# Eight quarters of projection placed among the sixteen groups of the sample indexer's scoring

## The edit

Eight points `As.g1`, `As.g3`, ... `As.g15` of one quarter each are put into `PLAN` ahead of `As.scores`. TensorE serves a quarter after the scores that are issued in each odd group's turn, ScalarE splits one after the copy of each odd group, and GpSimd splits up to `As.g5` and `As.g9` after its two gathers. SyncE's calls are as they were. The places of the points behind move with the sums; the places, as the list gives them:

| point | before | after |
|---|---|---|
| As.load | 34 | 34 |
| As.scores | 34 | 42 |
| As.idx | 94 | 102 |
| As.pt | 160 | 168 |
| Rs.normed | 198 | 206 |
| M.tiles | 202 | 206 |
| M3.out | 236 | 240 |
| Ms.num | 248 | 248 |
| in end | 248 | 248 |

```diff
-PLAN = [("in", 4), ("As.load", 6), ("As.scores", 0), ("As.idx", 60), ("A.load", 4)]
+PLAN = [("in", 4), ("As.load", 6)] + [(f"As.g{_g}", 1) for _g in range(1, 16, 2)] + [("As.scores", 0), ("As.idx", 60), ("A.load", 4)]
...
                 for x in (2, 3):
                     pool.wait_ge(pe_done, pe_at.at(L, f"As.t{4 * x - 5}"))
                     gather_kidx(L, x)
+                    cuts.upto(f"As.g{4 * x - 3}")
...
                     act.activation((vn, on)[g % 2][:, :], (pA, pB)[g % 2][:, :], ACT.Copy).then_inc(act_done, act_at.step(f"As.kt{g}"))
+                    if g % 2:
+                        cuts.upto(f"As.g{g}")
...
                     last.then_inc(pe_done, pe_at.step(f"As.t{g}"))
                     if g:
                         scores(g - 1)
+                    if g % 2:
+                        tiles.upto(f"As.g{g}")
                 scores(15)
```

## The computation

```python
def mixer_layer(h, pl, lw, pos, attend, st):
    c = split_cols(rmsnorm(h, g_norm) @ w_in)
    a_o = attend(heads(c['a_q'], A_HEADS), a_k, a_v, heads(c['a_iq'], IDX_HEADS), c['a_ik'], c['a_iw'])
...
    r_o, ret_s = retention(...)
    m_o, m_c, m_n, m_m = mlstm(...)
    g_o, gla_s = gla(...)
...
    h = h + mixed @ w_out
    h = h + jax.nn.sigmoid(h @ ple_gw) * (pl @ ple_w)

def indexer_select(qi, wi, ki, qpos, topk):
    s = jnp.einsum('bqhd,bld->bqhl', qi, ki) * (IDX_DIM ** -0.5)
    score = jnp.einsum('bqhl,bqh->bql', jax.nn.relu(s), wi) * (IDX_HEADS ** -0.5)
    score = jnp.where(vis, score, -jnp.inf)
    _, idx = lax.top_k(score, topk)
```

## The kernel as it stood

| | |
|---|---|
| median of 3 runs | 3315.58 us (3312.27 to 3321.07) |
| span of the profiled execution | 3309.6 us |
| PE busy | 2831.3 us, 86% |
| DVE busy | 1342.6 us, 41% |
| ACT busy | 954.6 us, 29% |
| POOL busy | 1093.5 us, 33% |
| PE's share of the chain that ended last | 75% (the projection matmuls of L1014: 59%) |

### One profiled run, no edit

How to read it: one execution, slowest core, us unless ns; L and a number is a source line. 1 busy time by engine, 2 the same in 40 slices (tenths; PEclk the granted TensorE clock), 3 DMA queues, 4 the chain that set the end, 5 groups by cost and what they waited for, 6 DMA issues and landing times.

```text
span 3309.6 us, 55543 instructions
## 1 busy us (share of the span) xinstructions
PE 2831.3 (86%) x21122; PEld 2695.1 (81%) x21122; DVE 1342.6 (41%) x2586; ACT 954.6 (29%) x1731; POOL 1093.5 (33%) x829
## 2 busy tenths in 40 slices
PE   4989878788978779999978997887889686998996
PEld 3989867777967779899978996877689576998996
DVE  4059345432333344333332781663032434431433
ACT  3212222212232243233332222221122323432431
POOL 2414312453321233244432342234333123232442
PEclk9979977899988779999987898898899788899998
DMA  3424421444431342333333344224536116232332
GB/s 140 118 59 113 157 62 51 135 144 145 137 128 51 90 139 68 101 93 92 92 104 92 85 116 138 58 74 146 172 93 204 47 52 175 62 98 87 90 91 87
DMA packets 179772, 346.25 MB, mean 105 GB/s; under 512 B 20928, under 2 KB 38096, under 8 KB 175104
## 3 DMA queue, kind: packets, MB, share of 16 engines
q1 hardware_dynamic: 155456, 285.44, 30.3%
q10 hardware_dynamic: 17856, 33.02, 2.7%
q0 software_dynamic: 6272, 25.17, 2.3%
HBM read 294.42 MB, written 49.14 MB: 104 GB/s over the span
## 4 chain that ended last, share of the span: by engine, by line
PE 75%; DVE 11%; ACT 4%; DMA 4%; issue 2%; SPq 2%; POOL 1%; DVEq 1%; ACTq 0%; POOLq 0%
PE gp L1014 59%; PE gp L1379 2%; DVE xl L1428 2%; PE pC L1221 2%; DMA raw<-in_w_in 1%; PE pC L1301 1%; PE pC L1323 1%; PE pC L1269 1%; DVE on L1452 1%; POOL sl L655 1%; PE pD L1094 1%; PE pA L1099 1%; PE pD L1096 1%; DVE sl L2006 1%; DMA m<-in_s_m 1%
## 5 line engine op out<-in xcount | busy, mean ns | idle before, releaser
L646 POOL TENSOR_TENSOR wl<-raw,wh 128x512 fp32r<-128x512 f32 x752 | 1023.9, 1366 | 2043.3 <-ACT wh L710 1999.0
L1014 PE MATMUL gp<-xh,wh 128*128 128x260 f32 x6016 | 1265.5, 293 | 123.6 <-POOL wl L646 66.0
L1014 PE MATMUL gp<-xl,wh 128*128 128x260 f32 x6016 | 1241.3, 289 | 0.0
L1014 PE MATMUL gp<-xh,wl 128*128 128x260 f32 x6016 | 1239.8, 289 | 0.0
L1014 PEld LDWEIGHTS gp<-xh,wh 128*128 128x128 f32 x6016 | 966.9, 196 | 136.6 <-issue 97.8
L1014 PEld LDWEIGHTS gp<-xl,wh 128*128 128x128 f32 x6016 | 960.8, 195 | 0.0
L1014 PEld LDWEIGHTS gp<-xh,wl 128*128 128x128 f32 x6016 | 957.6, 194 | 0.0
L710 ACT ACTIVATE wh<-raw 128x512 fp32r<-128x512 f32 x752 | 470.3, 631 | 1535.8 <-PE gp L1014 1447.9
L2035 DVE TENSOR_TENSOR ub<-ub,sl 128x520 f32<-128x520 f32 x32 | 32.5, 1014 | 223.8 <-ACT ub L990 223.8
L1813 DVE MAX8 sl<-sl 40x8 f32<-40x1025 f32 x64 | 78.2, 1221 | 19.6 <-DMA sl<-tmp_scores 8.4
L1815 DVE FIND_INDEX8 sl<-sl 40x8 uint32<-40x1025 f32 x64 | 77.5, 1211 | 0.0
(11 more groups left out here) (404 smaller groups left out, 2661.6 us busy)
## 6 DMA issues: line engine op xcount, KB each, us to landing
raw<-in_w_in SPq DMA_DIRECT2D x496, 256.0 KB, 3.1
raw<-in_w_out SPq DMA_DIRECT2D x128, 256.0 KB, 3.0
raw<-in_w_gate SPq DMA_DIRECT2D x128, 256.0 KB, 3.0
out_u<-ub ACTq DMA_DIRECT2D x124, 260.0 KB, 2.1
sl<-out_u SPq DMA_DIRECT2D x28, 1040.0 KB, 11.2
sl<-tmp_usr SPq DMA_DIRECT2D x24, 256.0 KB, 7.4
h<-in_x SPq DMA_DIRECT2D x4, 1040.0 KB, 8.0
tmp_mix<-sl SPq DMA_DIRECT2D x4, 1040.0 KB, 5.1
```

The lines of the kernel that those rows point to most:

```text
L646: pool.tensor_tensor(wl[s][:, :, :], raw[s][:, :, :], wh[s][:, :, :].bitcast(F32), ALU.subtract)\
L1014: last = pe.matmul(gp[q][:, j, 0:HALF], w[s][:, k, :], x[:, k0 + k, j, :], start=(start and k == 0 and w is wh and x is xh), stop=(stop an ...
```

## Measured

Faster: a run takes 1.3% less time than it did.

| | before | after |
|---|---|---|
| median | 3317.05 us (3312.27 to 3321.07, 4 runs) | 3270.26 us (3268.3 to 3277.97, 4 runs) |
| ratio | | 0.987 (95% interval 0.9854 to 0.9887) |
| profiled span | 3309.6 us | 3268.5 us |

Measured again on another chip, the ratio was 0.9891 (0.9863 to 0.992), 36 us.

A forecast was written before the change was run, and what follows sets the result against it. TensorE was taken to bound the kernel. Each of two layers pays 6 us in scoring and gets 17 back downstream: 2 x (6 - 17) = -22, hence 3293 us, 0.7% faster, range 3268 to 3326.

The forecast's parts named there:

- the price of the scoring stretch: Scoring groups: eight added quarters hold TensorE mostly at full clock, with some relapses to half clock; cost 6 us a layer.
- a pair of groups with a quarter at full clock: Scoring: 4.3 us for the pair, with a quarter 7.2 us, against 7.3 us now at half clock: free.
- The first place that lost quarters: M.tiles loses all four quarters; mLSTM loads issue once the mix store has landed, near 909 instead of 919.4: about 10 us.
- The second: Ms.num keeps eight of twelve quarters; VectorE's reduction sets the end, 5 us, and 2 more as the weight load goes.
- The stretch that keeps its sixty quarters: Directly behind the scoring stretch: it keeps its sixty quarters, so it gets no shorter.
- The way to the other side: Scoring: sparse groups pull the clock down, each quarter starts at half clock; 25 us a layer against 17, 3332 us; slower 0.15.

## Looking back

### Why the prediction was right, and where it was short

The forecast was 3293 us, 22 us faster; the kernel took 3270.26 us, and 43 us (0.987) and 36 us (0.9891) less than the kernel before in two comparisons. The direction and the mechanism were right; the sum was too small, above all in the price of the scoring stretch, and a small saving in the stretch behind it was left out.

**The main cause.** The eight quarters of each layer's projection are nearly free among the scoring groups, because their dense matmuls hold TensorE at full clock, and each covers one wait for VectorE. Before, the stretch was granted 0.55 of full speed and took 57.2 us (mean of four layers in two profiles); with eight quarters in it, 23 us of work, it is granted 0.94 to 0.97 and takes 60.6. Of a quarter's 3.07 us, by estimate, 1.7 are paid by the clock (a pair of groups without a quarter takes 7.34 us at half clock and would take 5.6 at full clock, twice the 2.82 of one group there) and 1.3 lie under the wait (5.6 + 3.07, less the 7.36 measured for a pair with a quarter). The eight quarters are gone from two later places where the chain ran through them, and the gain is what those gave back. With stand-in matmuls alone, of a quarter's shape and at the same points but with nothing moved, the kernel lost 5 us where 46 us of matmuls had been added; with the same quarters in a block behind the groups, at a clock of 0.55 and 0.54 in the groups, nothing was gained (ratio 1.0005); two at a time in every fourth group, at 0.68 and 0.77, they gained 13 us. The Trainium skill, "TensorE: Matmul & The Clock Gate", section "What's actually happening", says that a monitor of how busy TensorE has recently been sets its clock to one of two levels, 1.2 or 2.4 GHz. The traces agree on the levels: windows of 2 us inside these stretches read 0.50 or 1.00, and those between hold a change.

**The price of the stretch: the term that was mis-sized.** The prediction took 6 us a layer, "mostly full clock with some relapses". Measured, scoring grew by 3.4 us, and the sixty quarters behind it shrank by 1.5, since they start at full clock: 1.9 us. Its count of a pair of groups with a quarter at full clock, 7.2 us, was good (7.36). What was too high was its allowance for relapses, for which it gave no row: they came to three quarters of sixteen, at 4.6 us in place of 3.1. The relief of the sixty was left out of the sum.

**The first place that lost quarters** (M.tiles, ahead of the mLSTM's loads). The prediction had its four quarters leave the chain and the mLSTM loads go out behind the mix store, 10 us a layer. The stage fell from 72.0 to 59.9 us, 12.1 us: the loads went out 4.5 us behind the store, where about 6 had been allowed. The same store takes 4.4 us from issue to landing in the trace of the kernel before, so the 6 could have been read from there.

**The second** (Ms.num, in the mLSTM's sample part). It had VectorE's reduction set the end in place of the last four of twelve quarters, 7 us. The stage fell by 7.7 us (67.3 to 59.6): the store that had gone out 7.7 us behind the reduction's end (1174.89 against 1167.23) went out with it (1153.16 against 1153.13).

**The stretch that keeps its sixty quarters.** The prediction held that it gets no shorter. It kept its sixty quarters, and the eight come out of M.tiles and Ms.num, as said; but it did get 1.5 us shorter, by the clock at its start. With only four of the eight real and four stand-in bursts of matmuls, M.tiles was short (59 us) and Ms.num long (67 us).

**The whole.** A layer: 1.9 - 12.1 - 7.7, and 0.9 us lost in the mLSTM chunks between, make -17 us, so 34 us for two. The two pairs of profiled executions differ by 41.1 and 29.1 us, 35 in the mean, which agrees with 34. The ratios over all executions say 43 and 36. Where the 2 to 9 us over lie isn't shown; no stage that the change touches has them. The stretch through attention and retention, with the same quarters in either plan, moved between 504 and 512 us in sixteen readings, which makes one pair of profiles a poor measure of the whole.

**The way to the other side.** The prediction named one way to a slower kernel, at 3332 us, outside its own range: the clock falls between quarters and each starts at half clock. That does happen when four groups lie between two pairs of quarters (each pair took 7.1 to 8.3 us in place of 5.8), and even in one kernel with a quarter's matmuls in every second group two of them took 5.4 and 5.5 us. With one quarter to two groups it is the exception: 3 quarters of 16 in either profile of the changed kernel, each for a part of its length.

### What to carry to other kernels

Where TensorE does small work between waits at half clock, dense work put into the waits may cost next to nothing, as it brings the small work to full clock too; price such a stretch at both levels. Spacing decides: the same eight quarters gained about 40 us one at a time and 13 us two at a time. And when a list of places is cumulative, look for the place that ends up with less, as that is where the time comes back: here that was 700 and 900 us behind the change.

### What the runs showed of the hardware

- TensorE was busy in 45 of 57 us of scoring and still was granted only 0.55; no wait there was longer than 1.7 us. With dense quarters of 3.07 us in between, 52.65 of 60.9 us were busy, and 0.94 was granted.
- Whether the clock falls between two quarters differs from place to place and from run to run of the same kernel: 3 of 16 quarters took 4.6 us in either profile of the changed kernel, two of them at the same places and one at another. The Trainium skill, "TensorE: Matmul & The Clock Gate", section "What's actually happening", says of the moment of change that it varies between runs of one kernel. The traces agree: the quarters that met the lower clock were not all the same in the two profiles.
- One and the same kernel moved by 5 to 7 us between readings of one stretch of about 508 us of small steps and quarters (504.9 to 512.1 us before, 507.2 to 511.7 after).
